# A mixture-of-experts stage that weights its rows as they leave PSUM and adds them to the output by an accumulating scatter

## The diff under test

The row's gate is brought into slot order by one more set of matmuls in routing (`SG`, one number for a slot), and both halves of a pass's output are multiplied by it as they leave PSUM. The residual `HT` is stored to the output ahead of the experts, and each pass's scatter adds its rows to the output itself. An empty slot has gate 0 and now points to one of 128 spare rows behind the output, which so has 640 rows. Each scatter waits until the one before has landed. A pass now takes experts i and i + 32, which are of different groups, so that no token stands twice in one scatter; an overflow pass, whose blocks may hold the same token, makes two scatters, one for each half. The reload, the sums and the store at the end are left out.

```diff
+    put("token", p + 1 + np.array([[128 * n for n in range(4)]]))
+    put("spare", p + S)
...
@@ route_pe
+    for z in range(2):
+        for s in range(2):
+            for n in range(4):
+                v = K.blk_gate[s][:, n].rearrange("p (q z) -> p z q", z=2)[:, z]
+                last = e.matmul(K.ps[64 * z:64 * z + 64, b, 0:NP], K.row[s][:, n], v, start=s == 0 and n == 0, stop=s == 1 and n == 3)
+    last.then_inc(*K.expert_sum.mark("slot gates"))
...
@@ route_dve
-    e.tensor_scalar(fq[:, :], K.ps[:, b, 0:NP], 0.0, float(NOWHERE), ALU.is_equal, MUL).then_inc(*mark("nowhere"))
...
+    e.tensor_scalar(fq[:, :], K.ps[:, b, 0:NP], 0.0, K.cst("spare", 1), ALU.is_equal, MUL).then_inc(*mark("spare"))
+    e.tensor_scalar(fm[:, :], K.ps[:, b, 0:NP], -1.0, 0.0, ADD, MAX).then_inc(*mark("place"))
...
+    e.tensor_tensor(K.TOK[:, :], fm[:, :], fq[:, :], ADD).then_inc(*mark("src"))
...
+    for x in range(2):
+        e.scalar_tensor_tensor(K.blk_gate[x][:, :, :], K.blk_of[x][:, :, :], 0.0, over(K.GATES[:, x], 2 * NP), ALU.is_gt, MUL).then_inc(
+            *mark("slot gates", x))
...
+    e.tensor_copy(K.SG[:, :], K.ps[:, u % 8, 0:NP]).then_inc(*mark("gates of slots"))
...
@@ load_gate_up, load_down
-        src = w[i].rearrange("(p j) n -> p j n", p=128)
+        src = w[i // 2 + 32 * (i % 2)].rearrange("(p j) n -> p j n", p=128)
...
@@ scatter
-    sem = K.otok_more if more else K.otok_out[z]
-    e.indirect_dma_start(out=K.otok, out_offset=bass.IndirectOffsetOnAxis(ap=K.DST[:, q:q + 1], axis=0), in_=K.OUTB[:, z], in_offset=None,
-                         bounds_check=2 * S - 1, oob_is_err=False).then_inc(*sem.landing(q))
+    e.wait_ge(*(scattered(K, q - 1) if q else K.residual_out("h")))
+    for x in range(2 if more else 1):
+        at = K.MTOK[:, x, q - 32:q - 31] if more else K.TOK[:, q:q + 1]
+        if x:
+            e.wait_ge(*K.sum_more(q, 0))
+        e.indirect_dma_start(out=K.out, out_offset=bass.IndirectOffsetOnAxis(ap=at, axis=0), in_=K.OUTB[:, z], in_offset=None,
+                             bounds_check=S + 127, oob_is_err=True, compute_op=ADD).then_inc(
+            *(K.sum_more.landing(q, x) if more else K.sum_out[z].landing(q)))
...
@@ down_act, down_dve
-    e.activation(K.OUTB[:, z, 0:512], K.ps[:, 4 + 2 * z], ACT.Copy).then_inc(*K.act_expert.mark("out", q))
+    e.activation(K.OUTB[:, z, 0:512], K.ps[:, 4 + 2 * z], ACT.Copy, scale=K.SG[:, q:q + 1]).then_inc(*K.act_expert.mark("out", q))
...
-    e.tensor_copy(K.OUTB[:, z, 512:1024], K.ps[:, 5 + 2 * z]).then_inc(*K.dve_expert.mark("out", q))
+    e.tensor_scalar(K.OUTB[:, z, 512:1024], K.ps[:, 5 + 2 * z], K.SG[:, q:q + 1], None, MUL).then_inc(*K.dve_expert.mark("out", q))
...
@@ experts_sp
     e.dma_start(K.xtok.rearrange("(n p) d -> p n d", p=128), K.TK[:, :, :]).then_inc(*K.xtok_out.landing("x"))
+    e.dma_start(K.out[0:S].rearrange("(n p) d -> p n d", p=128), K.HT[:, :, :]).then_inc(*K.residual_out.landing("h"))
...
-    for n in range(4):
-        e.dma_start(K.OT[:, :, n, :], K.otok.rearrange("(s n p) d -> n p s d", s=2, p=128)[n]).then_inc(*K.ot_in[n].landing("o"))
-    for n in range(4):
-        e.wait_ge(*K.dve_expert("sum", n, 1))
-        e.dma_start(K.out[128 * n:128 * n + 128, :], K.HT[:, n]).then_inc(*K.result_out.landing(n))
-    e.wait_ge(*K.result_out(3))
...
@@ experts_dve
-    for n in range(4):
-        e.wait_ge(*K.ot_in[n]("o"))
-        e.scalar_tensor_tensor(K.HT[:, n], K.OT[:, 0, n], K.GATES[:, 0, n:n + 1], K.HT[:, n], MUL, ADD).then_inc(*K.dve_expert.mark("sum", n, 0))
-        e.wait_ge(*K.dve_expert("sum", n, 0))
-        e.scalar_tensor_tensor(K.HT[:, n], K.OT[:, 1, n], K.GATES[:, 1, n:n + 1], K.HT[:, n], MUL, ADD).then_inc(*K.dve_expert.mark("sum", n, 1))
...
@@ kernel
-    out = nc.dram_tensor("out", [S, D], F32, kind="ExternalOutput").ap()
+    out = nc.dram_tensor("out", [S + 128, D], F32, kind="ExternalOutput").ap()
```

More of the change, by code:

```diff
@@ L51, in const_columns @@
                     ("incu", 64), ("stru", 64), ("incl", 64), ("strl", 64), ("cumf", 128), ("cumb", 128),
-                    ("half", 256), ("tri", 128), ("iota8", 8), ("iota64", 64), ("iota16", NOV), ("iota80", 2 * NP), ("pair", 8)):
+                    ("half", 256), ("tri", 128), ("iota8", 8), ("iota64", 64), ("iota16", NOV), ("iota80", 2 * NP), ("token", 4), ("spare", 1)):
         CONSTS[name] = at
@@ L93, in constants @@
     put("iota16", np.repeat(np.arange(NOV)[None], 128, 0))
-    put("iota80", np.repeat(np.arange(2 * NP)[None], 128, 0))
-    put("pair", p + 1 + np.array([[512 * s + 128 * n for s in range(2) for n in range(4)]]))
+    blocks = np.arange(2 * NP)
+    blocks[:64] = np.arange(64) // 2 + 32 * (np.arange(64) % 2)
+    put("iota80", np.repeat(blocks[None], 128, 0))
+    put("token", p + 1 + np.array([[128 * n for n in range(4)]]))
+    put("spare", p + S)
     return out
@@ L387, in memory @@
         self.XN, self.TK, x = self.lay(xs0, ("XN", [128, KT, S]), ("TK", [128, 4, D]))
-        (self.HT, *self.XG, self.RW, self.RB, self.HID2, self.GATES, self.SRC, self.DST, self.OVI, x) = self.lay(
+        (self.HT, *self.XG, self.RW, self.RB, self.HID2, self.GATES, self.TOK, self.MTOK, self.SG, self.OVI, x) = self.lay(
             ring0, ("HT", [128, 4, D]), *((f"XG{i}", [128, D]) for i in range(3)), ("RW", [128, KT, 72]), ("RB", [128, 72]),
-            ("HID2", [128, 2, 2, 128]), ("GATES", [128, 2, 4]), ("SRC", [128, NP], I32),
-            ("DST", [128, NP], I32), ("OVI", [1, NOV + 1], I32))
+            ("HID2", [128, 2, 2, 128]), ("GATES", [128, 2, 4]), ("TOK", [128, NP], I32),
+            ("MTOK", [128, 2, NP - 32], I32), ("SG", [128, NP]), ("OVI", [1, NOV + 1], I32))
         four = ("gm", 4), ("gi", 4), ("am", 4), ("ai", 4), ("bm", 4), ("bi", 4), ("eid0", 4), ("eid1", 4), ("rk", 4), ("xo", 4), ("qq", 4), \
@@ L394, in memory @@
             ("LGT", 4, 72), ("go", 4, 8), ("ao", 4, 8), ("bo", 4, 8), ("pr", 4, 8, 8), ("ig", 4, 8), ("oh0", 4, 64), ("oh1", 4, 64), \
-            ("mm", 4, 64), ("rank", 4, 64), ("big", 4, 64), ("ovf", NOV, 64), ("ge", 4, 8)
+            ("mm", 4, 64), ("rank", 4, 64), ("big", 4, 64), ("ovf", NOV, 64), ("ge", 4, 8), ("mt", 2, NP - 32)
         *got, x = self.lay(x, *(("r" + n, [128, *shape]) for n, *shape in four))
@@ L407, in memory @@
         assert x <= ring0
-        self.OT, _ = self.lay(xs0, ("OT", [128, 2, 4, D]))
+        self.blk_gate = [self.lay(ring0 - 4096 + 2048 * s, (f"blkg{s}", [128, 4, 2 * NP]))[0] for s in range(2)]
         self.vd = self.dram("vd", [S, S])
-        self.xtok, self.otok = self.dram("xtok", [S, D]), self.dram("otok", [2 * S, D])
+        self.xtok = self.dram("xtok", [S, D])
     def diagonal(self, name, at):
@@ L473, in uses @@
         at = 0
-        for name, n in (("sq_oo", 4), ("out2", 8), ("n_ln2", 1), ("route", 1), ("tok", 16), ("rank", 1), ("place", 1)):
+        for name, n in (("sq_oo", 4), ("out2", 8), ("n_ln2", 1), ("route", 1), ("tok", 16), ("rank", 1), ("place", 1), ("slot_gates", 1)):
             self.u2[name] = 3000 + at
@@ L496, in signals @@
         self.xg_in = [s(f"xg_in{i}", "DMA") for i in range(3)]
[L497 to L500, removed]
+        self.sum_out = [s(f"sum_out{i}", "DMA") for i in range(2)]
+        self.xg_more, self.sum_more = s("xg_more", "DMA"), s("sum_more", "DMA")
+        self.residual_out = s("residual_out", "DMA")
         (self.gemm_sum, self.norm_sum, self.mix_sum, self.scale_sum, self.solve_sum, self.recur_sum, self.group_sum, self.score_sum,
@@ L2694, in route_pe @@
     last.then_inc(*K.expert_sum.mark("place"))
+    u = K.u["slot_gates"]
+    b = u % 8
+    for t in K.board.emptied(u - 8):
+        e.wait_ge(*t)
+    for s in range(2):
+        e.wait_ge(*K.dve_route("slot gates", s))
+    for z in range(2):
+        for s in range(2):
+            for n in range(4):
+                v = K.blk_gate[s][:, n].rearrange("p (q z) -> p z q", z=2)[:, z]
+                last = e.matmul(K.ps[64 * z:64 * z + 64, b, 0:NP], K.row[s][:, n], v, start=s == 0 and n == 0, stop=s == 1 and n == 3)
+    last.then_inc(*K.expert_sum.mark("slot gates"))
     K.board.point("PE", "routed")
@@ L2812, in route_dve @@
         e.wait_ge(*K.dve_route(s, "block one hot"))
-        e.tensor_tensor(o[:, :, :], o[:, :, :], over(K.cst("pair", 4, 4 * s), 2 * NP), MUL).then_inc(*mark("slots", s))
+        e.tensor_tensor(o[:, :, :], o[:, :, :], over(K.cst("token", 4), 2 * NP), MUL).then_inc(*mark("slots", s))
     u = K.u["place"]
@@ L2817, in route_dve @@
     e.wait_ge(*K.expert_sum("place"))
-    e.tensor_scalar(fq[:, :], K.ps[:, b, 0:NP], 0.0, float(NOWHERE), ALU.is_equal, MUL).then_inc(*mark("nowhere"))
-    e.wait_ge(*K.dve_route("nowhere"))
-    e.scalar_tensor_tensor(fm[:, :], K.ps[:, b, 0:NP], -1.0, fq[:, :], ADD, ADD).then_inc(*mark("place"))
+    e.tensor_scalar(fq[:, :], K.ps[:, b, 0:NP], 0.0, K.cst("spare", 1), ALU.is_equal, MUL).then_inc(*mark("spare"))
+    e.tensor_scalar(fm[:, :], K.ps[:, b, 0:NP], -1.0, 0.0, ADD, MAX).then_inc(*mark("place"))
```

(56 more changed lines are left out.)

## The program it belongs to

```python
def hierarchical_moe(h, wg_r, bg_r, we_r, be_r, w_gate, w_up, w_down):
    ...
    gsel = jnp.argmax(group_logits, axis=-1)
    gp = jnp.take_along_axis(group_prob, gsel[:, None], axis=-1)
    ...
    top_val, top_idx = lax.top_k(in_group, TOP_K_IN_GROUP)
    gates = gp * jax.nn.softmax(top_val, axis=-1)
    eid = (gsel[:, None] * EXPERTS_PER_GROUP + top_idx).reshape(-1).astype(jnp.int32)
    ...
        hid = jax.nn.silu(xb @ w_gate[e]) * (xb @ w_up[e])
        return hid @ w_down[e]
    ...
    out = (out.reshape(p_rows, d_).astype(jnp.float32) * buf_gate[:, None]).astype(h.dtype)
    y = jnp.zeros((n + 1, d_), h.dtype).at[buf_tok].add(out)[:n]

# in the layer
    x = x + hierarchical_moe(rms_norm_2(x, ln2_g), wg_r, bg_r, we_r, be_r, w_gate, w_up, w_down)
```

## Baseline

| what | value |
|---|---|
| time, median of 3 runs | 2851.36 us (2849.64 to 2853.24) |
| profiled execution, its own time | 2852.15 us |
| profiled execution, span | 2850.4 us |
| mean granted TensorE clock | 0.858 of full speed |
| busy: TensorE matmul, VectorE, ScalarE, GpSimd | 81%, 42%, 30%, 7% of the span |
| DMA | 377.27 MB |

### Profiler output for the unedited kernel

The page is one execution under the profiler, slowest core; times in us unless marked ns, Lnnn a source line. Parts: engine busy times, 40 slices in busy tenths (PEclk is TensorE's granted clock), DMA queues, the critical chain, the costliest instruction groups (busy, mean ns, idle before and its releaser), DMA issues. The chain is left out here.

```text
span 2850.4 us, 32608 instructions
## 1 busy us (share of the span) xinstructions
PE 2314.1 (81%) x13804; PEld 1694.5 (59%) x13804; DVE 1195.0 (42%) x1868; ACT 855.3 (30%) x1270; POOL 190.0 (7%) x190
## 2 busy tenths in 40 slices
PE   7889999958964667679999979867688588888884
PEld 5768888837822667458888858646676533333331
DVE  3346664374158444546664344434524411111112
ACT  4324443264242222334443243464103210101000
POOL 0000000000004111000000000000220011111100
PEclk9889999979986666789999989965757699999997
DMA  4112232222200110122222223210104199999996
GB/s 182 60 59 89 89 104 82 95 76 97 79 0 4 18 15 13 60 74 76 102 98 87 98 72 119 84 28 1 23 1 164 78 388 419 416 408 407 401 396 233
DMA packets 106597, 377.27 MB, mean 132 GB/s; under 512 B 54960, under 2 KB 55744, under 8 KB 67536
## 3 DMA queue, kind: packets, MB, share of 16 engines
q1 hardware_dynamic: 84848, 296.44, 28.1%
q10 hardware_dynamic: 9216, 67.11, 5.7%
q0 software_dynamic: 12384, 11.58, 1.4%
HBM read 375.31 MB, written 27.53 MB: 141 GB/s over the span
## 5 line engine op out<-in xcount | busy, mean ns | idle before, releaser
L579 PE MATMUL ps<-xh,wh 128*128 128x512 f32 x1384 | 552.8, 399 | 85.9 <-DVE wl L546 35.9
L580 PE MATMUL ps<-xl,wh 128*128 128x512 f32 x1384 | 548.1, 396 | 0.0
L581 PE MATMUL ps<-xh,wl 128*128 128x512 f32 x1384 | 547.4, 396 | 0.0
L546 DVE TENSOR_TENSOR wl<-raw,wh 128x2048 fp32r<-128x2048 f32 (+2 forms) x127 | 264.4, 2082 | 326.4 <-ACT wh L540 326.4
L579 PEld LDWEIGHTS ps<-xh,wh 128*128 128x128 f32 x1384 | 266.1, 192 | 159.7 <-issue 55.3
L2959 PE MATMUL ps<-egu,XT 128*64 128x512 f32 x1088 | 272.1, 657 | 84.5 <-DMA egu<-e_up 80.1
L581 PEld LDWEIGHTS ps<-xh,wl 128*128 128x128 f32 x1384 | 265.6, 192 | 56.4
L580 PEld LDWEIGHTS ps<-xl,wh 128*128 128x128 f32 x1384 | 266.4, 192 | 54.9
L540 ACT ACTIVATE wh<-raw 128x2048 fp32r<-128x2048 f32 (+2 forms) x127 | 220.3, 1735 | 82.7 <-PE ps L864 69.3
L2959 PEld LDWEIGHTS ps<-egu,XT 128*64 128x64 f32 x1088 | 94.8, 151 | 238.3 <-issue 222.3
L2977 DVE TENSOR_TENSOR HIDT<-ps,SIL 128x256 f32<-128x256 f32 x34 | 14.4, 424 | 350.1 <-ACT SIL L2969 350.1
(11 more groups left out here) (460 smaller groups left out, 3385.7 us busy)
## 6 DMA issues: line engine op xcount, KB each, us to landing
egu<-e_gate SPq DMA_DIRECT2D x68, 1024.0 KB, 14.5
egu<-e_up SPq DMA_DIRECT2D x68, 1024.0 KB, 25.5
ed<-e_down ACTq DMA_DIRECT2D x64, 1024.0 KB, 9.7
raw<-up SPq DMA_DIRECT2D x44, 1024.0 KB, 4.8
raw<-down SPq DMA_DIRECT2D x32, 704.0 KB, 4.0
raw<-rwkv_rkv SPq DMA_DIRECT2D x12, 1024.0 KB, 4.8
raw<-in_dn SPq DMA_DIRECT2D x8, 1024.0 KB, 4.8
raw<-sgu_u SPq DMA_DIRECT2D x4, 1024.0 KB, 8.3
```

The source lines that it names most:

```text
L546: e.tensor_tensor(K.WL[s][:, 0:n], K.RAW[r][:, 0:n], K.WH[s][:, 0:n].bitcast(F32), SUB).then_inc(*K.w_low.mark(i))
L579: e.matmul(o, h[:, q, k], x_high[:, k], start=k == 0, stop=False)
L580: e.matmul(o, h[:, q, k], x_low[:, k], start=False, stop=False)
L581: last = e.matmul(o, l[:, q, k], x_high[:, k], start=False, stop=k == KT - 1)
```

## A guess before measuring

The prediction took the 16 DMA engines to bound the expert stage. Its terms, -14 us for the tail, +65 for the scatters and +2 for gates by slot, gave +53 us, about 2904 us, range 2858 to 2995.

## On the chip

Change in run time: +2.2%.

The changed kernel took 2913.11 us, median of 4 runs (2909.97 to 2914.44), against 2851.23 us before: a ratio of 1.0215, 95% interval 1.0197 to 1.0233, or 62 us slower. The forecast was 2904 us, range 2858 to 2995.

What follows compares the result with a forecast made beforehand.

Steps and rivals of the forecast that it cites:

- The bound: Expert stage: the 16 DMA engines bind, 90% busy or more per slice from about 2280 us; TensorE waits 80.1 us for e_up.
- The bytes: Scatters of the passes: empty slots, skipped before, now add zeros to a spare row, so 18.9 MB move, 14.7 MB more.
- Their price: Scatters in the expert stage: extra bytes cost 36 to 51 us of saturated engines, with destination reads 65 us in all.
- an if in the prediction: Adding scatters: if an add also pays for reading its destination, 18.9 MB more cost 46 us at 413 GB/s.
- The end: Behind the passes: 19.5 us of reload, sums and store go, two overflow scatters in turn cost 5, so 14 us gained.
- The sum: Whole kernel: -14 for the tail, +65 for the scatters, +2 for gates by slot, together +53 us.
- the gates by slot: Gates brought into slot order in routing: forecast to add some 2 us.
- The chain of scatters: Passes: each scatter waits for the last; if full ones outlast a 16 us pass, time can pass 2990 us; no own chance.
- The rival that the engines take the writes in gaps: Expert stage: extra writes fit between weight packets, only the tail counts, 2838 us; faster was given 0.09.

## Afterwards

### Why the prediction was right

The main cause of the 62 us is the adding scatter in a stage where 16 DMA engines were already full with weights: it moves a row for each of 128 slots, empty or not, and each added row of 4 KB holds an engine for 327 ns (median) where a written one holds it for 159. In the 32 passes the scatter's queue went from 21.0 to 88.7 us of 16 engines, and the passes from 487.7 to 543.9 us. With the empty slots skipped the kernel took 2882.4 us, with rows written in place of added 2869.3 us, and with both 2852.8 us, against 2913.1 us for the change and 2850.6 us before.

- **The bound.** The prediction held that the DMA engines bound the passes. They did: their share was 1.00 before and 1.01 after, and TensorE's waits for e_up rose from 80.1 to 128.7 us. (Its "each slice 90% busy or more" leaves out the last slice, with the overflow passes and the end, which showed 6 tenths.)
- **The bytes.** It worked out 14.7 MB more, since empty slots had been skipped and now add zeros to spare rows. The queue moved 14.67 MB more.
- **Their price.** It took 65 us for the rows and for reading the destination of an add. The queue's engine time grew by 67.7 us, but the passes by only 56.2 us, and 11.2 us of these were still there when the empty slots were skipped and the rows written. So rows and adds were worth 45.0 us in the passes, and the term was some 20 us too high. That the add is dear by itself was an if in the prediction; writing the same rows without the add was 43.8 us faster. The Trainium skill (DMA: Bandwidth & Descriptors, Rules for kernel authors) says that an accumulating DMA reads its destination and writes it later. The trace agrees as far as it goes, 327 ns against 159; the page gives no price.
- **A term that it did not have.** It put nothing on the new pairing, experts i and i + 32 in one pass in place of neighbours. In the kernel before with the pairing alone the passes took 501.8 us in place of 487.7 and the end 6.0 us less; in all it seems to cost some 8 us (2858.6 us, against 2850.7), but its interval includes none.
- **The end.** It forecast 14 us less behind the passes; they became 1.5 us more, so this term was mis-sized by 16 us. Two things were missed. The overflow scatters, two in turn with all 128 rows added, took 9.9 us more after the last output (13.9 against 4.0) where 5 had been allowed, and that output came 6.0 us later, 4.5 of it since a gather stood behind a waiting scatter. And of the 23.7 us from the last landing to the end only 14.4 went, not 19.5: SyncE still waits 4.9 us for TensorE's queue at the kernel's last line, a wait of 0.2 us before.
- **The sum.** It was 53 us and became 62, or 57.9 between the two profiles. It held in part by luck: the passes and the gates by slot, forecast at 67, came out at 56.4, the end 16 us above its forecast, and the two misses nearly cancel. Within the passes, too, a price taken too high covered a pairing that was not priced.
- **The chain of scatters.** Feared as a pace of its own, it was not: a scatter landed in 12.8 us inside passes of 17 us, and with two output arrays, so that each scatter waits for the one two before, the kernel took 2911.7 us.
- **The rival that the engines take the writes in gaps.** There were no gaps; the time of 2838 us that it gave was not approached.

What stays open is how the price divides when only the routed rows are scattered. With the empty slots skipped, adding rows costs 29.5 us (2852.8 to 2882.4), 22.4 us of it in the passes, although the queue's engine time there rises by only 8.8 us (20.9 to 29.7) and the DMA share falls to 0.95. The packet records point to engines that are loaded unevenly: a scatter of some 25 rows (median) took 3.4 us from its first added packet to its last, where one of all 128 took 7.0. The skipped rows themselves left packets of 9 ns, 1.7 us of 16 engines in all. If a few engines carry most of the added rows, the weights wait for these while others stand idle. That this makes up the 22 us is not shown: the one run that moved the rows to other partitions took 2879.2 us, but its scatters got longer and not shorter (4.9 us), so it did not even out the load.

### What to carry to other kernels

Where a stage is bound by DMA engines, price a new transfer in engine time from the packet rows, not in bytes: rows that were skipped as out of bounds are nearly free (9 ns each here) only as long as they are skipped, and a row added in DRAM held an engine twice as long as a written one here. The sum over all engines is not enough where the rows fall on few of them: look how long one scatter takes from its first packet to its last. Work taken off the end of a kernel may have been hiding something else, so look for the wait that ends next before counting it. A fold of several steps into one DMA is to be tried where the DMA engines are idle; here the reload and sums it replaced stood in a stretch of 20 us, and what replaced them stood in 540 us of full queues.

### What the runs showed of the hardware that was not expected

- An added row of 4 KB took 327 ns of a DMA engine (median), a written or gathered one 159; GpSimd's part of the issue rose as well, from 1.00 to 1.58 us.
- A skipped row leaves a packet of 9 ns in the records: of 4 bytes where the scatter writes (6,784 packets of 4 bytes on the Pool queue in the passes with empty slots skipped, against 3,795 where the scatter skips none), and of 8 bytes where it adds (2,989 of them, beside 3,795 of 4 bytes).
- The time of a scatter does not go by the number of its rows: with hardly anything else in flight, 22, 36 and 128 added rows took 2.3, 3.7 and 3.4 to 3.7 us from the first packet to the end of the last, and as many written rows 0.7, 1.3 and 1.4 us (2.4 us in one of four scatters of 128).
